# Expert layers of a two-block network: where the remaining queries are made between the groups of picks

### Which function is being tuned?

```python
def peer_ffn(x, norm_g, q_w, sub_keys, u, v):
    h = rmsnorm(x, norm_g).reshape(T, D)
    q = (h @ q_w).reshape(T, PEER_HEADS, 2, PEER_HALF)          # 8 heads x 2 halves x 128
    s = jnp.einsum('thcd,ckd->thck', q, sub_keys).astype(jnp.float32)
    s1, i1 = lax.top_k(s[:, :, 0], PEER_TOPK)                   # 16 of 128 keys
    s2, i2 = lax.top_k(s[:, :, 1], PEER_TOPK)
    cand_s = (s1[..., :, None] + s2[..., None, :]).reshape(T, PEER_HEADS, PEER_TOPK * PEER_TOPK)
    cand_i = (i1[..., :, None] * N_KEYS + i2[..., None, :]).reshape(T, PEER_HEADS, PEER_TOPK * PEER_TOPK)
    best_s, best_pos = lax.top_k(cand_s, PEER_TOPK)
    idx = jnp.take_along_axis(cand_i, best_pos, axis=-1)
    gate = jax.nn.softmax(best_s, axis=-1).astype(x.dtype)
    def block(inp):                                             # 128 tokens at a time
        hb, ib, gb = inp
        a = jnp.einsum('nd,nhkd->nhk', hb, u[ib])
        w = gb * jax.nn.gelu(a, approximate=False)
        return jnp.einsum('nhk,nhkd->nd', w, v[ib])
```

### Which lines change?

The twelve queries are made in the first twelve groups (units 0 to 2), one beside every group, and not in every second group of units 0 to 5. On TensorE the query now stands behind the group's value products; the key scores of the previous query stay ahead of them. `query_beside` is also called by ScalarE's program, whose text is unchanged.

```diff
         def query_beside(n, group):
 
-            m = FRONT + (len(EVEN) * n + group) // 2
-            return m if group % 2 == 0 and m < SUBS else None
+            m = FRONT + len(EVEN) * n + group
+            return m if m < SUBS else None
...
                         m = query_beside(n, group)
                         if m is not None:
                             key_scores(m - 1)
+                        values(n, group)
+                        if m is not None:
                             query(m)
                         if m == SUBS - 1:
                             key_scores(m)
-                        values(n, group)
                         ple_beside_values(l, n, group)
```

### Where does the old version spend its time?

How to read it: one execution, slowest core, us unless ns; L and a number is a source line. 1 busy time by engine, 2 the same in 40 slices (tenths; PEclk the granted TensorE clock), 3 DMA queues, 4 the chain that set the end, 5 groups by cost and what they waited for, 6 DMA issues and landing times.

```text
span 2739.2 us, 32208 instructions
## 1 busy us (share of the span) xinstructions
PE 2461.3 (90%) x10416; PEld 1678.3 (61%) x10416; DVE 1915.0 (70%) x3841; ACT 1178.3 (43%) x2586; POOL 855.8 (31%) x700
## 2 busy tenths in 40 slices
PE   8999999999989999998998787789988998777688
PEld 7888788888778877986544333334765454333244
DVE  7885588888768875654676767666667676776675
ACT  4446744444564456563333333333453333323334
POOL 0005400000230026754333333444433333333442
PEclk9999999999999999999999889999999999999999
DMA  6654365556425553448999999999639999999996
GB/s 209 189 180 139 117 198 190 172 192 190 158 70 195 188 163 127 165 142 331 420 418 421 417 419 415 414 414 420 205 142 413 420 421 421 417 420 417 411 414 265
DMA packets 142240, 783.39 MB, mean 286 GB/s; under 512 B 15904, under 2 KB 16416, under 8 KB 76576
## 3 DMA queue, kind: packets, MB, share of 16 engines
q0 software_dynamic: 73728, 536.90, 47.4%
q1 hardware_dynamic: 65648, 237.45, 26.1%
q10 hardware_dynamic: 2736, 7.46, 0.9%
HBM read 780.69 MB, written 1.05 MB: 285 GB/s over the span
## 4 chain that ended last, share of the span: by engine, by line
PE 48%; DMA 22%; issue 9%; DVE 8%; ACT 7%; POOL 6%; another core or an unknown queue 0%; POOLq 0%; ACTq 0%; SPq 0%; DVEq 0%
DMA arena<-experts,arena 22%; PE ps L717 11%; PE ps L1300 6%; PE ps L1303 6%; PE ps L718 6%; PE ps L695 5%; PE ps L696 5%; PE ps L697 5%; POOL ring_lo L401 4%; DVE arena L2723 2%; ACT row L1912 2%; POOL arena L2840 1%; PE ps L1258 1%; ACT arena L1905 1%; ACT L1903 1%
## 5 line engine op out<-in xcount | busy, mean ns | idle before, releaser
L2723 DVE SCALAR_TENSOR_TENSOR arena<-arena,ps 128x1024 f32<-128x1024 f32 x512 | 616.4, 1219 | 370.3 <-DMA arena<-experts,arena 354.0
L1300 PE MATMUL ps<-arena,row 128*128 128x512 f32 x1024 | 568.3, 638 | 197.3 <-ACT row L1912 190.3
L2840 POOL DMA_INDIRECT arena<-experts,arena x512 | 485.3, 948 | 761.4 <-PE ps L1303 508.9
L1303 PE MATMUL ps<-arena,row 128*128 128x512 f32 x1024 | 549.7, 620 | 0.0
L717 PE MATMUL ps<-hT,ring_hi 128*128 128x512 f32 x1408 | 503.4, 400 | 2.9 <-DVE hT L2239 2.7
L394 ACT ACTIVATE ring_hi<-ring 128x1024 fp32r<-128x1024 f32 x408 | 429.8, 1058 | 172.4 <-PE ps L697 127.4
L1300 PEld LDWEIGHTS ps<-arena,row 128*128 128x128 f32 x1024 | 198.2, 202 | 474.5 <-ACT row L1912 259.5
L401 POOL TENSOR_TENSOR ring_lo<-ring,ring_hi 128x1024 fp32r<-128x1024 f32 x139 | 334.5, 2416 | 235.0 <-ACT ring_hi L394 212.7
L718 PE MATMUL ps<-hT,ring_lo 128*128 128x256 f32 x1408 | 395.9, 281 | 0.0
L1303 PEld LDWEIGHTS ps<-arena,row 128*128 128x128 f32 x1024 | 205.5, 201 | 266.4 <-issue 266.4
L401 DVE TENSOR_TENSOR ring_lo<-ring,ring_hi 128x1024 fp32r<-128x1024 f32 x269 | 324.1, 1228 | 18.3 <-ACT ring_hi L394 17.6
(11 more groups left out here) (350 smaller groups left out, 3599.4 us busy)
## 6 DMA issues: line engine op xcount, KB each, us to landing
ring<-stream SPq DMA_DIRECT2D x424, 512.0 KB
arena<-experts,arena POOLq DMA_INDIRECT x512
row<-rows_in ACTq DMA_DIRECT2D x11, 512.0 KB, 5.2
arena<-stream SPq DMA_DIRECT2D x8, 512.0 KB, 5.8
queries_in_ring_hi<-stream SPq DMA_DIRECT2D x8, 512.0 KB
queries_in_w<-stream SPq DMA_DIRECT2D x4, 512.0 KB, 7.8
queries_in_h_lo<-stream SPq DMA_DIRECT2D x4, 512.0 KB, 5.3
x<-x_in SPq DMA_DIRECT2D x1, 1024.0 KB, 5.3
```

The costliest lines, as they stand in the source:

```text
L1300: lower = pe.matmul(ps[:, 2 * tb, :], diag, v[:, 0:HALF], start=first, stop=end)
L1303: pe.matmul(ps[:, 2 * tb + 1, :], diag, v[:, HALF:D], start=first, stop=end)\
L2723: last = dve.scalar_tensor_tensor(u, u, 1.0, h, ALU.mult, ALU.mult, accum_out=R["a"][:, n % 2, k:k + 1])
L2840: pool.indirect_dma_start(R["held"][:, g % HELD, :], None, experts, bass.IndirectOffsetOnAxis(ap=idx[:, n % 2, k:k + 1], axis=0))\
```

### How long did it take before?

| what | value |
| --- | --- |
| time, median of 3 runs | 2742.69 us (2741.33 to 2744.24) |
| span of the profiled execution | 2739.2 us |
| PE busy | 2461.3 us, 90% |
| DVE busy | 1915.0 us, 70% |
| ACT busy | 1178.3 us, 43% |
| POOL busy | 855.8 us, 31% |
| chain that ended last | PE 48%, DMA 22%, issue 9%, DVE 8%, ACT 7%, POOL 6% |
| moved by DMA | 783.39 MB, mean 286 GB/s |

### Did it help?

Change in run time: +5.6%.

The changed kernel takes 2892.57 us, median of 4 runs (2890.99 to 2895.52), beside 2742.01 us for the kernel before on the same chip (2741.15 to 2744.24): a ratio of 1.0555, 95% interval 1.054 to 1.057. It is slower by 150.6 us, where 87 us were forecast.

What follows compares the result with a forecast made beforehand. The prediction took the gathers of expert rows (DMA) as the bound. Twelve serial rounds of 178 us against 120, less 10 of backlog and 4 at the start, left 44 us a layer, 87 in all: 2830 us, range 2790 to 2866.

Steps and rivals of the forecast that it cites:

- The main cause: Twelve groups of units 0 to 2: ScalarE, in order, waits for the query before the next weights, so nothing overlaps.
- the DMA is the bound: Gathers of expert rows: all DMA engines full at 421 GB/s, 10.0 us a group; time lost to starving isn't recovered.
- the round: One group with a query, values to diagonals in series: about 14.4 us, against 10.0 us of gathers.
- Two unit starts: Starts of units 1 and 2: two more table loads of 1.28 us each; twelve rounds then take 173 + 5 = 178 us.
- the start: First group of a layer: 4 us taken off, since the first query no longer stands ahead of it.
- the backlog's credit: DMA queue: about 10 us a layer taken off, as a gather lands 15.18 us after it was free to go.
- The sum: Units 0 to 2: 178 us against 120, 58 us late; less 10 and 4 leaves 44 a layer, 87 us taken for two.
- The way to the other side: Query groups: slots freed 3.9 us earlier let gathers start earlier, some 5 us for both layers, 2737 us; faster 0.03.

### Why was the prediction right in direction and cause and wrong in size?

**The main cause.** The query behind the value products made every group with a query a serial round. ScalarE's program is in order: it waits for the group's query, copies it, copies the key scores, and only then makes the next group's weights and diagonals, for which TensorE waits. A round took 14.8 us at full clock, and up to 20.2 us with a unit's start in it and the clock below that, where the group's gathers need 10.0 us, so freed slots came late and the DMA queue ran dry (290 GB/s in place of 419 over units 0 to 3). With the order changed alone, queries still in every second group, the kernel took 2870.6 us, 129 us more than before. With the pace changed alone it took 2743.9 us, ratio 1.0008 (0.9999 to 1.0018). With TensorE's program of the changed kernel and only ScalarE's copies moved behind the next weights it took 2775.5 us, 117 us less than the changed kernel. The Trainium skill, "PSUM — Partial Sum Buffer", section "Engine vs sequencer instructions", describes the queues of ScalarE, VectorE and GpSimd as strictly first in, first out. By that rule the weights can't pass the waiting copy; the trace agrees, with 13.3 us of standing at the copy (to 1384.41 us) before any weights.

**Right: the DMA is the bound, and its lost time isn't recovered.** The prediction read from a DMA share of 1.01 that any time in which the gathers starve is lost for good. In the first expert layer 32.5 MB fewer were moved over 252 us, worth 78 us, and the layer ended 75 us late; after the last query the DMA was at 421 GB/s again, no more than before.

**Right, small misses: the round.** It was put at 14.4 us from old rows (value products 6.87, query and key score 3.90, copy at most 0.6, score copies to diagonals 2.92, which add up to 14.3) and measured 14.77 us; the hand-overs between the engines were left out. Two unit starts were counted at 2.56 us each. The rounds that run into units 1, 2 and 3 are three, each 2.3 us or more longer (17.04 us against 14.77 us).

**Right in size by luck: the start.** 4 us a layer were taken off since the first query no longer stands ahead of the first value products. These do begin 5.9 us sooner (1286.06 us against 1291.92 us). But with the pace changed alone, where that query still stands ahead, they begin at 1287.29 us, 4.6 us sooner: most of it is a wait of 6.05 us that only the trace of the kernel before has, ahead of the early queries.

**Wrong: the clock was left out.** The sum added up rows at full speed and had no term for a clock that falls in the new idle time. In the serial round TensorE stands idle about 3.0 us ahead of the value products (5.3 us at a unit's start), and then, in most rounds, the granted clock is at the lower of its two levels, 1.2 GHz for 2.4 GHz, for the first of them. The timeline of the changed kernel at a unit's start:

```profile
1353.34 2.08 PE L1300 MATMUL ps<-arena,row 128*128 128x512 f32 x2 [5.26 <-ACT row L1913]
...
1355.20 1.91 PE L1303 MATMUL ps<-arena,row 128*128 128x512 f32 x2
...
1359.89 1.02 PE L1300 MATMUL ps<-arena,row 128*128 128x512 f32 x2
```

The first products after 5.26 us of idle time take 1.9 to 2.1 us, those from 1359.89 on 1.02 us (entries of this view overlap; 1.02 us here is the 0.86 us of the chain). Nine of the first layer's twelve rounds, three of them with a unit's start, came to 16.5 to 20.2 us; in three the clock held, and they took 14.8 us. With the idle time filled by 6 products that nobody reads (11 at a unit's start) eight rounds were 14.8 us, the two into units 1 and 2 17.0 us, and the time 2852.6 us: the fills gave back 2892.6 - 2852.6 = 40 us. This is the term that put the time out of the range. The Trainium skill, "TensorE: Matmul & The Clock Gate", section "Loop structure matters more than you think", says that the loop nest determines whether matmuls stay warm; its bad case is a long wait for a DMA ahead of every matmul. By that rule a round with a wait in it pays more than the wait; the runs agree for a wait that is ScalarE's work, with 40 us for the fills.

**Wrong: the backlog's credit.** 10 us a layer were taken off for gathers already queued. How much came back shows in the first layer, as the difference between how late unit 3's value products start and how late the layer ends (by GpSimd's first L401 that writes `gate_parts_at`, 1926.50 us before). In the changed kernel it is 79.2 us (1491.88 us against 1412.71 us) and 75.1 us (2001.58 us): 4 us of credit. With the idle time filled by 6 unread products it is 61.9 us (1474.58 us) and 59.7 us (1986.16 us): 2 us. With ScalarE's copies moved behind the next weights it is 20.6 us (1433.33 us) and 17.4 us (1943.87 us): 3 us. The old row showed how long a gather waited in the queue, not how much of that a late consumer gets back. A likely reason is that slots come free in bursts of four, 8 us and more apart from the next burst, so that the queue stands empty between them while later gathers wait for their slots; no run isolates this.

**The sum.** What is left without the clock's fall can be read from the same run with 6 unread products. Its profiled execution is 116 us longer than that of the kernel before (2855.2 us against 2739.2 us; the median 111.5 us), where the prediction had 87. In its first layer twelve rounds take 187.2 us (1287.35 to 1474.58), where 178 were forecast; they begin 4.6 us sooner than before, where 4 were forecast; and the same groups had taken 120.8 us before, not 120. So unit 3 is 61.9 us late, not 54, and with 2 us of credit instead of 10 the layer is 59.7 us late instead of 44. The second layer adds 56.3 us. The clock adds 40 us, and this makes the 150 us. Most of the miss of 64 us is the clock; the rest is the backlog's credit (about 15 us in this run) and the rounds (about 13 us), 4 us more together than between the medians.

**The way to the other side** was that slots freed earlier in a query's group could speed the gathers by 5 us. Nothing of it shows: the DMA was full before, so an earlier slot had nothing to give, and the order alone cost 129 us.

### What carries over to other kernels?

Before moving a piece of work behind another on one engine, follow it into the in-order program of the engine that consumes it: what stands behind that wait there is moved too. A serial round on a chain that was overlapped before has to be priced twice, once in its own length, and once in the clock that TensorE loses in the idle time it creates: rows at full speed underrate the products behind a new wait, here by 40 us beside 111 us for the length. A backlog read from one transfer's long way through the queue is no credit of that size: of 10 us, 2 to 4 us came back. And a density that looks close (10.8 us of TensorE beside 10.0 us of gathers) cost nothing measurable here: twelve groups took 8.6 us more in the first layer, and its end was 4.4 us late in the one execution profiled.

### What did the runs show of the hardware?

- TensorE's idle time of 3.0 us in each of 24 rounds (5.3 us and more at a unit's start) cost 40 us by the clock alone; the clock fell in some rounds and held in others of the same shape (17.4 us for the round from 1371.13 us, 14.8 us for the one from 1388.56 us). Unread products in the idle time kept the granted clock at 1.00 and made the kernel faster by 40 us.
- A gather stood 15.18 us from free slot to landing in the kernel before, yet only 2 to 4 us of a layer's lateness came back in three runs with late consumers.
- An fp32 product of 128x128 by 256 columns ran as two matmuls and took 0.43 us (5.18 us for twelve).
